# Conformer decoder trunk on 8 cores: the start of the feed-forward with a ramp of one tile, second convolution parts in the pair banks

### What is the reference?

```python
def conformer_conv(h, w1, b1, w_dw, b_dw, ln_g, ln_b, w2, b2):
    u = h @ w1 + b1
    a, g = jnp.split(u, 2, axis=-1)
    u = a * jax.nn.sigmoid(g)
    u = depthwise_causal_conv(u, w_dw, width=31) + b_dw
    u = jax.nn.silu(layer_norm(u, ln_g, ln_b))
    return u @ w2 + b2

c_act = jax.nn.silu(c)
for i in range(2):
    sh_m, sc_m, g_m, sh_f, sc_f, g_f = jnp.split(c_act @ ada_w[i] + ada_b[i], 6, axis=-1)
    h = modulate(rms_norm(x, norm_mix_g[i]), sh_m, sc_m)
    y = conformer_conv(h, ...) if i == 0 else multiscale_pool(h, ...)
    x = x + (1.0 + g_m) * y
    h = modulate(rms_norm(x, norm_ffn_g[i]), sh_f, sc_f)
    x = x + (1.0 + g_f) * ((silu(h @ w_gate) * (h @ w_up)) @ w_down)
return rms_norm(x, final_g)
```

### What does the change do?

The order of the end of the first stage and of the start of the feed-forward is rewritten. The split of chunks 6 and 7 moves from behind tile 2 to behind tile 1. Their second parts write to the pair banks 2 to 5; those of chunk 6 stand between the input chunks of mixer product 0, whose first four outputs are accumulated together, and those of chunk 7 behind the statistics of the feed-forward's norm of tile 0 and are evicted by VectorE. Squares and mean of tile 0 and squares of tile 1 stand before the end of the first stage. Mixer products 1 to 4 are woven into the feed-forward of tiles 0 to 3. GpSimd's queue stores the first parts of chunks 4 to 7 and loads half of chunk 7; GpSimd also squares tiles 2 and 4 of "a3" and tile 1 of "f0". Layer norm 0 and the feed-forward's norm of tile 0 rotate over four temporaries. The weights for mixer product 2 come in three parts, the last block of pointwise weights in two halves. The cut diff:

```diff
-SPLIT = TB0[3]
+SPLIT = TB0[2]
...
-    "ln": [None, (0.4, 0.84), (0.52, 0.91), (0.47, 1), (0.21, 0.8)],
-    "a3": [None, (0.41, 0.72), (0.53, 1), (0.86, 1)],
-    "f0": [(0.18, 0.2, 0.27), (0.23, 0.28, 0.84), (0.11, 0.24, 0.71), (0.51, 0.71, 0.97), (0.6, 0.65, 0.88)],
-    "pw2": [(0.09, 0.49), (0.8, 0.98), (0.19, 0.99), (0.49, 0.95), (0.58, 0.94)],
+    "a3": [(0.3, 0.36, 0.75), (0.12, 0.2, 0.75), (0.12, 0.2, 0.75)],
+    "sq3": [(0.55, 0.85), (0.4, 0.8)],
+    "f0": [(0.71, 0.74, 1), (0.6, 0.64, 0.95), (0.6, 0.64, 0.95), (0.6, 0.64, 0.95)],
+    "pw2": [(0.26, 0.55), (0.03, 0.38), (0.03, 0.38), (0.03, 0.38)],
     "pm": [(0.19, 0.36, 0.65), (0.19, 0.45, 0.93), (0.16, 0.54, 0.95), (0.18, 0.55, 0.87), (0.35, 0.42, 0.95)],
     "q": [(0.18, 0.43), (0.07, 0.47), (0.13, 0.53), (0.16, 0.41), (0.31, 0.51)],
     "mix": [(0.69, 0.84), (0.49, 0.87), (0.45, 0.9), (0.51, 1), (0.57, 0.99)],
     "f1": [(0.01, 0.21, 0.69), (0, 0.25, 0.71), (0.02, 0.18, 0.56), (0.29, 0.34, 0.92), (0.2, 0.5, 0.63)],
-    "stats": [(0, 0), (0.89, 0.89)],
-    "late": [0.96],
+    "late": [0.3],
...
+POOL_SQ3 = [("a3", 2), ("a3", 4), ("f0", 1)]
...
+POOL_UP = 4
+POOL_V = [(4, 0), (5, 0), (6, 0), (7, 0)]
...
-HELD = {1: ("w1", 3), 7: ("w2", 0), 13: ("ada", 9)}
+HELD = {1: ("w1", 3), 7: ("w2", 0), 8: ("w2", 1), 10: ("ada", 9), 16: ("w2", 2)}
 BLOCKS = {(1, 4): [("mods", 4), ("ada", 6)], (3, 4): [("mods", 5), ("der", 0, "gm")]}
 BLOCKS2 = {2: [("mods", 6), ("ada", 7)], 5: [("mods", 7), ("ada", 8)], 8: [("mods", 8)],
-           16: [("mods", 9), ("der", 0, "ffn"), ("ada", 10)]}
+           17: [("mods", 9), ("der", 0, "ffn"), ("ada", 10)]}
...
-    base += [(oc, j) for js in (TILES[:3], TILES[3:]) for oc in (6, 7) for j in js]
+    base += [(oc, j) for js in (TILES[:2], TILES[2:]) for oc in (6, 7) for j in js]
     after = {i: [] for i in range(len(base))}
-    for c, at in enumerate(((1, 2), (3, 4), (5, 6), (8, 9), (10, 11), (13, 14), (16, 16), (18, 18))):
+    for c, at in enumerate(((1, 2), (3, 4), (5, 6), (7, 8), (9, 10), (11, 12), (14, 15), (15, 16))):
         if c in (6, 7):
-            after[at[0] - 1].append(("halo", c))
+            after[at[0]].append(("halo", c))
         for g in range(NG):
             after[at[g // 4]].append(("conv", c, g, 0))
-    for c, at in ((2, 3), (3, 5), (4, 7), (5, 10), (6, 12), (7, 15)):
+    for c, at in ((2, 3), (3, 5), (4, 7), (5, 9), (6, 11), (7, 13)):
         for q in range(4):
             after[at + q // 2].append(("cm", c, q))
+    after[13].append(("up7",))
     for at, t in HELD.items():
         after[at].append(t)
     for i, t in enumerate([("xb", j, c) for j in TILES for c in range(NCH)]):
-        after[8 + i // 4].append(t)
+        after[2 + i // 3].append(t)
+    for c in range(NCH):
+        for j in range(2):
+            after[14 + c // 2 if c < 6 else 11 + c].append(("sq", "a3", j, c))
+    after[18] += [("st", "a3", 0), ("mean", 0), ("vr", 0), ("rt", "a3", 0)]
     for i, (oc, j) in enumerate(base):
         out += [("bw", oc // 2)] if j == 0 and oc % 2 == 0 else []
         out += pw1(oc, j) + glu(oc, j) + ([("cm", 1, 2), ("cm", 1, 3)] if i == 0 else []) + after[i] + BLOCKS2.get(i, [])
-        if i >= 17:
-            out += sq("a3", 0)[2 * (i - 17):2 * (i - 16)]
-    out += [("conv", 6, g, 1) for g in range(NG)] + sq("a3", 0)[6:7] + sq("a3", 1)[:6] + sq("a3", 0)[7:] + lnorm(0)[:2]
-    out += [("mods", 10)]
-    return out + sq("a3", 1)[6:] + [("conv", 7, g, 1) for g in range(NG)]
-
+    return out
+
+
+def ramp():
+
+    ln0 = [("ln", 0, c) for c in range(NCH)]
+    con6, con7 = ([("conv", c, g, 1) for g in range(NG)] for c in (6, 7))
+    out = [("st", "a3", 1), ("mean", 1), ln0[0], ("vr", 1), ln0[1]]
+    for c in range(2, NCH):
+        out += [ln0[c], con6[c - 2]]
+    out += con6[6:]
+    pw2 = with_squares([("pw2", 0, do) for do in range(NCH)], "f0", 0)
+    out += pw2[:1] + [("wt", 0, 0)] + pw2[1:] + [("rt", "a3", 1), ("st", "f0", 0), ("rt", "f0", 0)]
+    return out + con7 + [("mods", 10), ("ada", 11)] + norm("f0", 0)[3:]
 
 def order():
 
-    out = first_order()
-    out += [("rc", "a3", 0), ("w2", 1), ("ada", 11), ("wt", 0, 0)]
+    out = first_order() + ramp()
     before = None
-    first = [("ln", 0, c) for c in range(NCH)]
-    for k in range(NTL + 3):
-        tracks = []
-        if 2 <= k < NTL + 2:
-            at, lo, hi = PLACE["f0"][k - 2]
-            tracks += [(norm("f0", k - 2)[:2], at, at), (norm("f0", k - 2)[2:], lo, hi)]
-        if k < NTL:
-            tracks.append((first if k == 0 else lnorm(k)[3:] if k < 3 else lnorm(k),) + (PLACE["ln"][k] if k else (0, 0.95)))
-        if k < 2:
-            tracks.append((lnorm(k + 1)[:2],) + PLACE["stats"][k])
-        if 1 <= k < NTL - 1:
-            tracks.append((sq("a3", k + 1),) + PLACE["a3"][k])
-        if k == 2:
-            tracks.append(([("wt", 0, 1)], 0.3, 0.3))
+    for t in range(NTL):
+        tracks, pw2 = [], []
+        if t < NTL - 1:
+            at, lo, hi = PLACE["f0"][t]
+            tracks += [(norm("f0", t + 1)[:2], at, at), (norm("f0", t + 1)[2:], lo, hi)]
+            pw2 = with_squares([("pw2", t + 1, do) for do in range(NCH)], "f0", t + 1)
+        if t == 0:
+            tracks.append(([("ln", 1, c) for c in range(NCH)], 0, 0.12))
+            tracks.append(([("wt", 0, 1)], 0.02, 0.02))
+            tracks.append((sq("a3", 2), 0, 0.15))
             tracks.append(([("mods", 11), ("ada", 12), ("der", 0, "gf")], PLACE["late"][0], PLACE["late"][0]))
-        if k == NTL + 1:
+        if t < NTL - 2:
+            at, lo, hi = PLACE["a3"][t]
+            tracks += [(lnorm(t + 2)[:2], at, at), (lnorm(t + 2)[3:], lo, hi)]
+        if t < NTL - 3:
+            tracks.append((sq("a3", t + 3),) + PLACE["sq3"][t])
+        if t == 3:
             tracks.append(([("wt", 0, 2)], 0, 1))
-        pw2 = with_squares([("pw2", k - 1, do) for do in range(NCH)], "f0", k - 1) if 1 <= k <= NTL else []
         u = []
-        for p in range(2 if k >= 3 else 0):
-            u += ffn_unit((0, p, k - 3), before)
-            before = (0, p, k - 3)
-        base = weave(u, (pw2,) + PLACE["pw2"][min(k - 1, NTL - 1)]) if u else pw2
-        out += weave(base, *tracks) if base else [s for t in tracks for s in t[0]]
+        for p in range(2):
+            u += ffn_unit((0, p, t), before)
+            before = (0, p, t)
+        base = weave(u, (pw2,) + PLACE["pw2"][t]) if pw2 else u
+        out += weave(base, *tracks)
...
+        UPA_off = [UP_off, UP_off + 2 * NG * NB * 2 - NG * SPLIT * 2]
+        UPA = [view(o, [NG, SPLIT], BF16) for o in UPA_off]
+        RSL_off = UPA_off[1] + NG * SPLIT * 2 - NMAX * 4
+        RSL = view(RSL_off, [NMAX], F32)
+        UPB_off = [RSL_off - NG * (HALO + NB - SPLIT) * 2, UP_off + 2 * NG * NB * 2]
+        UPB = [view(o, [NG, HALO + NB - SPLIT], BF16) for o in UPB_off]
+        MEANT_off = [UP_off + NMAX * 4, UP_off, MEAN_off, MEAN_off, MEAN_off]
+        MEANT = [view(o, [NMAX], F32) for o in MEANT_off]
...
-                return SQZ
+                return HA[:, :, NMAX:NMAX + NMAX]
             if (k, j) == ("a3", 1):
-                return SQF
+                return HA[:, :, :NMAX]
             return {"a1": SQ1, "a3": SQA, "pm": SQP, "f0": SQF}.get(k, SQL)
 
         def sq_home(k, j):
 
-            return {"a1": "1", "pm": "P", "a3": "ZF"[j] if j < 2 else "A"}.get(k, "F")
+            return {"a1": "1", "pm": "P", "a3": ("H0", "H1")[j] if j < 2 else "A"}.get(k, "F")
...
+        def stored(c, h):
+
+            if (c, h) in POOL_V:
+                return d_vp[c], 16 * NG
+            return d_v[c % 3], 16 * NG * (c // 3 + 1 if h == 0 else 3 if c == 6 else 2)
...
+            return RSL if (k, j) == ("a3", 1) else RS[1] if k in ("a3", "pm") else RS[0]
...
+            if s in SECOND:
+                return PSB[2 + SECOND.index(s) % 4]
...
+        def tb_of(s):
+
+            i = TBS_I[s]
+            return (TB + SG)[i % 4] if i < RAMP_TB else TB[i % 2]
+
+        def tb_before(s):
+
+            i = TBS_I[s]
+            return TBS[i - 4 if i < RAMP_TB else max(n for n in range(i) if tb_of(TBS[n]) is tb_of(s))]
...
-                up_load(0)
-                for c in range(1, NCH):
+                for c in range(3):
                     up_load(c)
-                    v_store(c - 1)
+                v_store(0)
+                up_load(3)
+                v_store(1)
+                up_load(4)
+                v_store(2)
+                v_store(3)
+                for c in range(5, NCH):
+                    up_load(c)
                 up_load(6, 1)
-                v_store(7)
...
-                def w2(h):
-                    e.wait_ge(pe_pw1.sem, pe_pw1.at["pw1", 7 if h else 1, NTL - 1])
-                    if h == 1:
-                        e.wait_ge(d_up[(NCH - 1) % 3], up_need(NCH - 1, 1))
-                    a = NCH // 2
-                    e.dma_start(out=W2[:, a * h:a * (h + 1), :],
```

(174 more changed lines are left out.)

141 lines of the change are left out of this document (75 added, 66 removed).

### What did one profiled run look like?

How to read it: one execution, slowest core, us unless ns; L and a number is a source line. 1 busy time by engine, 2 the same in 40 slices (tenths; PEclk the granted TensorE clock), 3 DMA queues, 4 the chain that set the end, 5 groups by cost and what they waited for, 6 DMA issues and landing times.

```text
span 1341.1 us, 23902 instructions; the slowest of 8 cores (1330.8 to 1341.1 us)
## 1 busy us (share of the span) xinstructions
PE 1262.7 (94%) x8312; PEld 718.8 (54%) x8312; DVE 701.0 (52%) x1179; ACT 539.4 (40%) x987; POOL 103.2 (8%) x143
## 2 busy tenths in 40 slices
PE   2989997789999999999999989999999999999996
PEld 1446664345555555555555655565555555555553
DVE  1356653656645544344345567676444444444766
ACT  2563587887614311111113678774111111113344
POOL 2000000022200000101001212300000000000000
PEclk9999998899999999999999999999999999999999
DMA  9967965870005009659330005315320404000222
GB/s 190 238 116 135 180 107 96 146 119 1 1 1 79 17 11 148 89 93 138 75 62 1 1 1 95 55 42 95 54 42 1 71 1 62 10 1 7 49 96 102
DMA packets 51314, 94.87 MB, mean 71 GB/s; under 512 B 20480, under 2 KB 42112, under 8 KB 43520
## 3 DMA queue, kind: packets, MB, share of 16 engines
q0 software_dynamic: 17968, 74.52, 32.4%
q1 hardware_dynamic: 33232, 18.83, 5.9%
HBM read 144.12 MB, written 8.39 MB: 114 GB/s over the span
## 4 chain that ended last, share of the span: by engine, by line
PE 78%; ACT 6%; DMA 4%; DVE 4%; issue 4%; SPq 3%; POOL 1%; DVEq 0%; ACTq 0%; POOLq 0%
PE ps L922 21%; PE ps L937 21%; PE ps L911 21%; DMA sb<-adaw 3%; PE ps L866 3%; PE ps L869 3%; PE ps L897 2%; PE ps L850 2%; SPq L612 2%; PE ps L952 1%; PE ps L883 1%; DMA sb<-sb 1%; PE ps L818 1%; SPq L621 1%; ACT sb L1035 1%
## 5 line engine op out<-in xcount | busy, mean ns | idle before, releaser
L1345 DVE SCALAR_TENSOR_TENSOR sb<-ps,sb 128x384 f32<-128x384 f32 (+2 forms) x560 | 350.3, 642 | 60.8 <-PE ps L937 26.1
L937 PE MATMUL ps<-sb 128*128 128x384 bf16 (+2 forms) x1760 | 347.3, 337 | 4.5 <-DVE sb L1339 3.6
L922 PE MATMUL ps<-sb 128*128 128x384 bf16 (+2 forms) x1760 | 346.1, 338 | 0.0
L911 PE MATMUL ps<-sb 128*128 128x384 bf16 (+2 forms) x1760 | 343.3, 336 | 0.8 <-DVE sb L1339 0.8
L1141 ACT ACTIVATE sb<-ps 128x384 f32<-128x384 f32 (+2 forms) x220 | 111.6, 508 | 573.3 <-PE ps L911 573.0
L1339 DVE TENSOR_TENSOR sb<-ps,sb 128x384 bf16<-128x384 f32 (+2 forms) x220 | 128.7, 585 | 405.6 <-PE ps L922 379.3
L937 PEld LDWEIGHTS ps<-sb 128*128 128x128 bf16 x1760 | 169.8, 97 | 137.7 <-issue 8.8
L922 PEld LDWEIGHTS ps<-sb 128*128 128x128 bf16 x1760 | 169.1, 97 | 138.2 <-issue 4.0
L911 PEld LDWEIGHTS ps<-sb 128*128 128x128 bf16 x1760 | 168.7, 96 | 135.9 <-issue 1.6
L1035 ACT ACTIVATE sb<-sb 128x384 bf16<-128x384 f32 (+6 forms) x200 | 99.5, 537 | 55.3 <-DVE sb L1345 37.8
L1090 ACT ACTIVATE sb<-sb 128x384 bf16<-128x384 f32 (+2 forms) x120 | 84.2, 723 | 29.2 <-DVE sb L1253 29.0
(11 more groups left out here) (75 smaller groups left out, 701.9 us busy)
## 6 DMA issues: line engine op xcount, KB each, us to landing
sb<-adaw POOLq DMA_DIRECT2D x24, 1024.0 KB, 10.6
sb<-wg POOLq DMA_DIRECT2D x8, 1024.0 KB, 10.3
sb<-wu POOLq DMA_DIRECT2D x8, 1024.0 KB, 16.6
sb<-wd POOLq DMA_DIRECT2D x8, 1024.0 KB, 20.9
sb<-w POOLq DMA_DIRECT2D x4, 1024.0 KB, 10.4
sb<-x POOLq DMA_DIRECT2D x2, 1792.0 KB, 46.8
y<-sb SPq DMA_DIRECT2D x2, 1792.0 KB, 5.7
sb<-sb SPq DMA_DIRECT2D x48, 65.5 KB, 6.8
```

The source lines that it names most:

```text
L911: m = e.matmul(cols(pair_banks(s)[0], n), ring[slot_of(L, p)][0][:, kc, fi * 128:(fi + 1) * 128], uv(k, j, kc), start=kc == 0, stop=kc == ...
L922: m = e.matmul(cols(pair_banks(s)[1], n), ring[slot_of(L, p)][1][:, kc, fi * 128:(fi + 1) * 128], uv(k, j, kc), start=kc == 0, stop=kc == ...
L937: m = e.matmul(bank_of(s)[:, :n], ring[slot_of(L, p)][2][:, fi, do * 128:(do + 1) * 128], z[:, fi, :n], start=fi == 0, stop=fi == nf - 1)
L1345: e.scalar_tensor_tensor(xv(k, j, c), cols(bank_of(s), n), gate, xv(k, j, c), ALU.mult, ALU.add).then_inc(dve_x.sem, 1)
```

### How fast was the old version?

| | |
|---|---|
| median of 3 runs | 1344.13 us (1341.69 to 1548.65) |
| profiled execution, device time | 1342.85 us |
| span of its slowest core (1) | 1341.1 us |
| PE busy | 1262.7 us (94%) |
| DVE, ACT, POOL busy | 701.0, 539.4, 103.2 us |
| mean granted clock, cores | 0.98 to 0.984 |

### Did it help?

Run time went up by 0.58%.

The changed kernel takes 1350.92 us (median of 13 runs, lowest 1343.45) against 1342.49 us before: a ratio of 1.0058, 95% interval [1.0043, 1.0072]. It is slower by a little over half a per cent, where 1329 us were forecast. Of the 13 runs of each kernel three took 43 to 206 us longer than the median, in the changed kernel with a granted clock of 0.881 to 0.953 on four cores; the ratios and intervals here use the others.

The account below looks back on a forecast made before the run. Before the first feed-forward gate a chain, not TensorE's work, was taken to bound the kernel. Of at most 26.7 us, 12 stay lost, so 14.7 us gained: from 1344.1 to about 1329 us, range 1318 to 1341.

Parts of the forecast that it names:

- At most 26.7 us can come back: Before the first feed-forward gate, 215 to 290 us: 18.1 us of idle PE plus 8.6 us of lower clock bound the gain.
- The clock's share of it, 8.6 us: Between 215 and 290 us: granted clocks of 0.89, 0.77, 0.80 and 0.97 in four 15 us windows cost about 8.6 us.
- The ramp returns 14.7 us: Start of the feed-forward: of at most 26.7 us, 12 us stay lost, so 14.7 us are gained.
- 3 us for the chain of chunk 7 into the first statistics: Chunk 7's first part goes store, square, statistic with some 7 us of matmuls between; 3 us allowed as lost.
- 4 us for late up weights of piece 1: Feed-forward gates: piece 1's weights wait for layer norm 1, and its up weights may come 4 us late.
- 3 us for tile 2's statistics: Feed-forward: stores in the weights' shadow may hold tile 2's statistics for 3 us.
- The way to 1350 us: Strongest slower case: stores and weight loads queue in each other, tile 2's norm and piece 1 each hold PE 15 us, clock falls.

### Why was the prediction wrong?

The forecast was 1329 us, 14.7 us gained, all from the start of the feed-forward. The measured time is 1350.92 us against 1342.49 us, a ratio of 1.0058 [1.0043, 1.0072].

**The main cause** is the new order of loads and stores of the convolution's chunks in SyncE's queue. The changed kernel with that order alone put back takes 1337.73 us (0.9969 [0.9957, 0.9981] of the kernel before), 13 us less. The kernel before with the new order alone takes 1359.41 us (1.0148 [1.0106, 1.019]), 17 us more by the median of four runs; two of these ran with a lower granted clock on some cores, and the other two are 11 and 14 us above. SyncE issues its transfers one after the other, and the new order places the loads of chunks 3 and 4 directly behind the stores of chunks 0 and 1, whose landing frees their buffers. SyncE then stands still for 11.2 to 19.8 us in two waits of up to 10 us, on every core; before, two other batches of transfers, of 5 to 8 us each, lay between such a pair and SyncE did not wait at all for a landing. The load of chunk 5 is also put behind two stores and began at 180.2 instead of 168.4 us (slowest cores). There the convolutions of chunks 3, 4 and 5 wait 5.04, 5.09 and 9.83 us, and behind each wait matmuls run at the lower clock: the granted clock is 0.79 from 160 to 200 us, with PE busy 25.08 of 40 us.

The Trainium skill, page "DMA: Bandwidth & Descriptors", section "Anatomy of one DMA — SWDGE (gpsimd) path", says that DMA engines do not wait on semaphores and that the wait is made by the issuing sequencer before dispatch; its section "Two DMAs through the same engine are not ordered" asks for just such a wait between dependent transfers. The traces agree with the first: the 10 us gaps lie on SyncE's own queue, before the load is issued, and everything queued behind stands still with it.

**Step by step.**

- *"At most 26.7 us can come back", from idle time and clock between 215 and 290 us.* The step that failed. It counted only what the ramp (the stretch from the last pointwise product to the first gates) could return and put the cost of the first stage at nothing, though the diff rewrites SyncE's queue, the slots of the convolution and the stores in it. On the average of the eight cores the last pointwise product ends at 227.8 instead of 210.0 us, 17.8 us later. Of this 1.4 us is work moved into the first stage, so the first stage lost 16.4 us: 9.7 us come back when the queue order alone is put back, and 6.7 us do not.
- *The clock's share of it, 8.6 us.* Counted too high: it charges the lower clock to whole windows, while PE loses by it only where it is busy. Over the busy times it is 8.21 x 0.11 + 11.53 x 0.23 + 11.38 x 0.20 + 12.46 x 0.03 = 6.2 us, so about 24.3 us could have come back (an estimate, since the clock of a window is a mean).
- *The ramp returns 14.7 us.* Nearly so. The stretch from the end of the last pointwise product to the first gate of piece 2 went from 277.0 to 263.6 us, 1.4 us of it by moved work, so 12.0 us came back. With the queue put back it is 262.7 us. Filling with the second convolution parts works: on core 0 the products of the first mixer tile and the 40 convolution matmuls between them run from 244.0 to 254.0 us without a wait.
- *3 us for the chain of chunk 7 into the first statistics.* No wait of the statistics stands there. Instead the convolution waits 2.8 us between the first parts of chunks 6 and 7 for ScalarE's eviction, on every core. That the two sizes agree is chance.
- *4 us for late up weights of piece 1, 3 us for tile 2's statistics.* PE has no wait for the feed-forward's weights at all; GpSimd's squares of tile 2 cost it 0.7 to 2.5 us by core. In their place stand 3.6 us before the first mixer product, put down to VectorE's variance, and 3.6 to 3.8 us before the first and second matmul of the first gate, for ScalarE's modulated chunks; on core 0 seven of its matmuls then took 4.16 us at the low clock.
- *The way to 1350 us: stores and weights queue in each other, tile 2 and piece 1 hold PE.* That this way ended at 1350 us and 1350.92 were measured is luck. The loss lies before 240 us, in transfers of activations, and neither tile 2 nor piece 1 holds PE for long.

**Why the slowest core lost more than the mean.** In the profiled executions the mean of the eight spans rose by 3.7 us (1336.3 to 1340.0), but the slowest by 6.6 us (1341.1 to 1347.7). The convolution's waits are uneven, from 7.3 us on one core to 20.0 us on another, and the core with 20.0 us is the slowest. The metric takes the longest.

**The rival that fell.** Putting the convolutions of chunks 3 to 5 back by one product took 1348.01 us, 1.0053 [1.003, 1.0077], the same as the changed kernel, with SyncE still waiting 18.2 to 23.5 us. Put back together with the queue order it took 1339.56 us, no better than the queue order alone.

**What stays open.** The cause of the other 6.7 us of the first stage is not shown. With the queue order of before the last pointwise product still ends at 218.1 us on average, 8.1 us later than before. On core 4 it is 8.7 us later, and its trace shows where: the convolution of chunk 3 begins 4.25 us late and its 20 matmuls take 4.46 instead of 2.37 us, a wait of 2.77 us for an eviction follows, and the product behind it takes 2.75 instead of 1.46 us. That is 10.4 us in all with another wait of 0.5 us beside it, against three waits for DMA of 2.9 us together before. The profile puts the 4.25 us down to VectorE's matrices, but those of chunk 3 were finished at 148.0 us, before the wait began, while its load was issued until 145.0 us and had to land: the wait is for the load, by elimination. Putting the slots back did not bring the time down. GpSimd's stores, the split load of chunk 7 and the moved loads of mixer weights were not tried alone. The two placements in the queue (loads 3 and 4 directly behind their stores, load 5 behind two stores) were only moved together, so the share of each is not known. Nor was it tried how much of a landing is due to the weight loads in flight beside it. But the kernel before with the new order, whose weight loads are not moved, has the same waits of SyncE, 14.8 to 19.0 us.

### What carries over to other kernels?

A queue that is served in order must not hold a dependent transfer right behind the one whose landing it needs: leave as many independent transfers between them as cover the landing, here two batches of 5 to 8 us each for a wait of up to 10 us. When a change promises to remove the idle time of one stage, read every queue it rewrites in the stages before it; the sum of what a stage can give back is not a forecast of the kernel. The wait is seen first as a wait of the issuing queue on a transfer, an entry that was not there before, and only then as waits of PE. And where a wait is put down to an engine, look whether what it waits for had been done before the wait began.

### What did the runs show of the hardware?

The landing of equal transfers differed threefold between two stretches. The DMA answers of the changed kernel's core 0, for 146 to 163 us and for 163 to 181 us (KB each, median us to landing):

```profile
sb<-w POOLq DMA_DIRECT2D x1, 1024.0 KB, 11.0
sb<-sb SPq DMA_DIRECT2D x8, 64.5 KB, 8.7
...
sb<-sb SPq DMA_DIRECT2D x16, 64.5 KB, 2.8
```

Eight stores beside a 1 MB load of weights take 8.7 us to land, sixteen of the same size 2.8 us in the next stretch, which has a load of weights of half that size. Page "DMA: Bandwidth & Descriptors" of the Trainium skill, section "Issuing engines are not separate DMA queues", says that transfers started by different engines run on the same 16 DMA engines and interleave; the two medians agree with that, but the load of weights was never taken away to show it.

A short wait of PE can cost more than itself. With the queue order of before, core 4, then in the changed kernel, core 7:

```profile
152.75 4.46 PE L990 MATMUL ps<-sb 128*128 128x258 bf16 x20 [4.25 <-DVE sb L1463]
...
167.21 2.37 PE L994 MATMUL ps<-sb 128*128 128x258 bf16 x20 [2.75 <-DMA sb<-sb]
```

Behind the wait of 4.25 us, 20 matmuls of 258 columns took 4.46 us instead of 2.37, so about half as much again was lost to the lower clock (1.2 GHz instead of 2.4). Behind the wait of 2.75 us they took 2.37 us and nothing more was lost.
